# Three expert weight sets fetched ahead of the block table, with the transposed rows, the routing tables and the shared expert's gated rows in other regions

## The chip, the cores and the metric

One core of a Trainium2 chip runs the whole layer. The metric is the device time of one execution in microseconds. All tensors are float32.

## The reference

The layer is a mixer (Mamba-2 scan and Hyena convolution, merged by gates) followed by a mixture of experts, with 512 latent tokens of width 1024. The change lies in the mixture of experts: 64 experts of width 256, 6 for each token, and one shared expert.

```python
def swiglu(x, wg, wu, wd):
    return (jax.nn.silu(x @ wg) * (x @ wu)) @ wd

def moe(h, p):
    xf = h.reshape(b * l, d)
    idx, w = route(xf, p['router_w'], p['router_bias'])        # top 6 of 64, limited by groups
    routed = routed_experts(xf, idx, w, p['e_w_gate'], p['e_w_up'], p['e_w_down'])
    shared = swiglu(xf, p['sh_w_gate'], p['sh_w_up'], p['sh_w_down'])
    return (routed + shared).reshape(b, l, d)
```

`routed_experts` sums, for each token, the outputs of its experts times their weights.

## The kernel before, in words

One SBUF tensor, the `arena`, holds everything; regions of it are named by their offset, and regions with different lives overlap. Semaphores are written by hand.

**Up to the experts.** The mixer ends with the output projection (L1744), four token tiles of 128 rows. Each tile is normalised and modulated into `h2`, stored to DRAM (`h2_dram`, SP, L1399), transposed into `h2T` by PE and ACT (L1122, L1136), and scored by the router (L1130). `route_dve` picks the 6 experts. Then PE makes the shared expert's gate and up rows from `h2T` (L1758, four steps, each counted on `s_shm`), and between them the sums that the routing tables need (`ranks_pe`, `order_pe`). DVE works out the tables: `order_dve` (L1154) gives each expert a place in the order of processing, `arank`, and `slots_dve` places each token row.

**Blocks and pairs.** The rows of an expert are cut into blocks of 64. PE works on two blocks at a time, a pair: one in columns 0 to 63, one in 64 to 127. The experts are processed by rank. Before, expert 0 has rank 0 and expert 1 rank 1, whatever the router says, since their weights are fetched ahead; the other experts that have rows follow, in an order that deals experts with several blocks out between those with one. `ecol` (five columns, one row for each block or rank) is turned into `table` by PE (L1776) and DVE (L2274), and `s_brow` tells that it is ready: which set a block needs, in which slot it lies, which expert has which rank, and after which pair a slot is free.

**Slots.** The weights of an expert are 3 MB: gate and up 2 MB, down 1 MB. Rank a goes to slot a mod 5. Slots 0, 1 and 2 start at the ring of the earlier phases; slot 2 holds the shared expert's weights first. Slots 3 and 4 lie where the mixer's gates were; before, the first half of this stretch also holds `h2T`, followed by the routing tables, up to the start of the shared rows `shg`, which lie in slot 4.

**SP's order.** SP fetches ranks 0 and 1 while the last token tile is finished (L1396, L1403), then waits for the table (`s_brow`) and the shared gate-up (`s_shm`), fetches rank 3, waits for the shared output (`s_shy`), fetches ranks 2 and 4 (L1418 to L1425), and only then marks the sets as landed, in the order of ranks (`s_ready`, `s_dready`, L1426 to L1430). From there `stream` runs for each further rank a: wait until PE is done with rank a - 5 and fetch the gate-up of a; fetch the down weights of a - 2 in the same way; wait for the gate-up of a - 1 and mark it; wait for the down weights of a - 3 and mark them. All of it is one queue, in order.

**The loop on the other engines.** POOL gathers the rows of a pair from `h2_dram` into `xg` by an indirect DMA and adds the outputs of a pair to `y_dram` by another. PE transposes the rows (L1240), ACT copies them out (L1301). The first block of a pair takes its weights from the slot itself; for the second one ACT copies the gate-up (L1293, two halves) and DVE the down weights (L1297) into `gu_b` and `down_b`, so that PE can run both blocks side by side (L1256 and L1259, then L1279 and L1281). On PE the gate-up of pair p is followed by the transposes of the hidden rows of pair p - 1 (L1271) and its down step. POOL clears half of `y_dram` beforehand, from the cleared tile `xg` (L1526 to L1529); ACT stores residual and shared output to the other half (L1977) once the shared output is added.

Of the kernel before, what the change touches and what calls it, by code (L numbers as in the profile page):

```python
# [11 lines left out]
ALU = mybir.AluOpType  # L12
# [7 lines left out]
P = 128  # L20
D = 1024
KD = D // P
L = 512
LT_ = L // P
# [10 lines left out]
E, TOPK, DE = 64, 6, 256  # L35
# [7 lines left out]
SLOTS, SLOT_LEN = 5, 3 * 2 * D  # L43
PRELOADED = 2
TWO_PI = 6.283185307179586
# [65 lines left out]
def build(nc, d):  # L111

    with ExitStack() as ctx:
# [46 lines left out]
        phase_at = fixed.at  # L160
# [100 lines left out]
        assert r.at <= phase_at  # L261
        h2T = r.take(KD, L)
        scores = r.take(LT_, E)
# [21 lines left out]
        rank = r.take(LT_, E)  # L285
        over_b = r.take(LT_, E)
        dest = r.take(LT_, E)
# [21 lines left out]
        small_f = r.take(4)  # L309
        assert r.at <= phase_at + 2 * KD * L, r.at  # L310
        r = Region(phase_at + 2 * KD * L)
        shg = r.take(2, L)
        onehot = r.take(LT_, TOPK, E)
# [3 lines left out]
        xg = r.take(2, D)  # L317
        row_mark = Region(r.at).take(2, TOPK, P)
        xgT = r.take(2, KD, P)
# [834 lines left out]
        def order_dve(dve, link):  # L1154
# [20 lines left out]
            link(V.scalar_tensor_tensor(arank, active, -1000.0, turn[:, 0], ALU.mult, ALU.add))  # L1175
            link(V.tensor_scalar(arank, arank, 1001.0 + PRELOADED, None, ALU.add))
            for a in range(PRELOADED):
                last = V.memset(arank[:, a:a + 1], a + 1.0)
            link(last)
# [150 lines left out]
        def _(sp):  # L1330
# [71 lines left out]

            load_gu(1, 1)  # L1403
            load_down(1, 1)

# [8 lines left out]
            sp.wait_ge(s_brow, 2)  # L1414
            sp.wait_ge(s_shm, 4)
            sp.sem_inc(s_pseen, 1)
            active_n = nc.sync.value_load(nstep[0:1, 1:2], min_val=TOPK, max_val=E)
            for a in (3, 2, 4):  # L1418
                if a == 2:

                    sp.wait_ge(s_shy, 2 * LT_)
                    sp.sem_inc(s_pseen, 1)
                e = expert_at(a)
                load_gu(a, e)
                load_down(a, e)  # L1425
# [55 lines left out]
        def _(pool):  # L1481
# [43 lines left out]

            nc.gpsimd.memset(xg, 0.0).then_inc(s_xz, 1)  # L1526
            pool.wait_ge(s_xz, 1)
            for t in range(LT_):
                pool.dma_start(y_dram[L + t * P:L + (t + 1) * P, :], xg[:, 0]).then_inc(s_yz, 16)  # L1529
            pool.wait_ge(s_tok, 1)  # L1530
            pool.wait_ge(s_h2st, 16 * LT_)
            pool.wait_ge(s_yz, 16 * LT_)

# [305 lines left out]
        def _(act):  # L1839
# [102 lines left out]
            for t in range(LT_ + 1):  # L1942
                if t >= 1:
                    h2T_act(act, t - 1)
                if t < LT_:
                    act.wait_ge(s_x1, 4 * t + 4)
                    if t >= 1:
                        act.wait_ge(s_ss, SS2 + t)
                    nc.scalar.activation(squares2, x1[:, t], ACT.Square,
                                         accum_out=small[:, 16 + t:17 + t]).then_inc(s_ss, 1)  # L1950
                    act.wait_ge(s_rs, RS2 + 2 * t + 1)
                    nc.scalar.activation(small[:, 32 + t:33 + t], small[:, 24 + t:25 + t],
                                         ACT.Sqrt).then_inc(s_rs, 1)
                if t >= 1:
                    scores_act(act, t - 1)
            for f in range(2):
                act.wait_ge(s_shm, f + 1)
                nc.scalar.activation(shg[:, f, :], bank(f), ACT.Silu).then_inc(s_sha, 1)
# [12 lines left out]
            act.wait_ge(s_ready, ready)  # L1971
            act.wait_ge(s_h2st, 16 * LT_)
            for half in range(2):
# [430 lines left out]
```

## Time and profile before

| what | before |
|---|---|
| time, median of 3 runs | 1690.12 us (1686.37 to 1690.6) |
| the profiled execution, its own time | 1687.44 us |
| its span | 1685.6 us |
| mean granted TensorE clock | 0.957 |
| PE busy | 1528.6 us (91%) |
| DVE busy | 682.6 us (40%) |
| ACT busy | 463.9 us (28%) |
| POOL busy | 311.5 us (18%) |
| weights of experts, gate-up and down | 53 fetches of 2048 KB, 53 of 1024 KB |
| DMA in the chain that ended last | 20%, of it `arena<-in_w_down` 16% |

All times below are microseconds from the start of the span of this execution. A busy share over the span is a mean over stages with different limits; the expert loop is read from its own stretches. The granted clock is a share of TensorE's 2.4 GHz. In rows of order in time, the first number is the start, the second the duration, and the bracket at the end tells how long the engine had been idle and what released it. SPq is SP's queue: its rows are DMA issues, not landings.

### The profile page before, as it was taken

Reading aid. Unit: us, or ns where it says so; the run is one execution under the profiler, and the core shown is the slowest. Engines: PE = TensorE matmul, PEld = TensorE weight load, DVE = VectorE, ACT = ScalarE, POOL = GpSimd, SP = SyncE. Lnnn points to the kernel's source line nnn. Section 1 sums busy time; section 2 is a strip of 40 time slices with the busy share of each in tenths; the row PEclk is TensorE's granted clock in tenths of the full one; section 3 lists DMA queues with packets and bytes.
Section 4 is the critical chain, followed back from the end, with each engine's and each line's share of the span. In section 5 each row is a group of like instructions: output and inputs, shape, how many; then the busy total and the mean of one; then the engine's idle time right before and its main releaser. Section 6 shows DMA issues by size and latency. Waiting matters only on the chain.

```text
span 1685.6 us, 21500 instructions
## 1 busy us (share of the span) xinstructions
PE 1528.6 (91%) x6407; PEld 887.9 (53%) x6408; DVE 682.6 (40%) x1064; ACT 463.9 (28%) x584; POOL 311.5 (18%) x270
## 2 busy tenths in 40 slices
PE   5999899987999999999899988969999999999892
PEld 2655666554444588876588878533333333333330
DVE  1221155772322366662568745752222222222223
ACT  3333114223112121210232103014444333433331
POOL 0000044530001134331000210011222222223221
PEclk9999999798999999999999999989999999999996
DMA  8101102002122100000545642268999999999964
GB/s 343 71 29 47 50 0 100 1 1 109 50 75 81 56 7 13 13 1 25 212 175 189 269 187 87 113 243 317 377 333 395 353 365 376 372 369 366 365 220 154
DMA packets 47004, 291.25 MB, mean 173 GB/s; under 512 B 10239, under 2 KB 13383, under 8 KB 24296
## 3 DMA queue, kind: packets, MB, share of 16 engines
q1 hardware_dynamic: 31240, 259.04, 39.4%
q0 software_dynamic: 12816, 27.30, 6.6%
q10 hardware_dynamic: 2896, 4.20, 0.8%
q8 instruction: 34, 0.56, 0.1%
q14 instruction: 18, 0.15, 0.0%
HBM read 280.01 MB, written 29.88 MB: 184 GB/s over the span
## 4 chain that ended last, share of the span: by engine, by line
PE 24%; DMA 20%; DVE 5%; SPq 4%; issue 3%; ACT 1%; POOL 1%; ACTq 0%; DVEq 0%; POOLq 0%
DMA arena<-in_w_down 16%; PE ps L1037 8%; SPq L1409 3%; PE ps L1744 3%; PE ps L1256 3%; PE ps L1279 2%; PE ps L1040 2%; DMA token_outputs<-arena 1%; PE ps L918 1%; DMA arena<-in_w_in 1%; PE ps L1002 1%; PE ps L1758 1%; DMA arena<-h_rows,arena 1%; PE ps L1784 1%; DVE arena L1089 1%
## 5 line engine op out<-in xcount | busy, mean ns | idle before, releaser
L1256 PE MATMUL ps<-arena 128*64 x656 | 296.3, 606 | 21.6 <-ACT arena L1301 13.6
L1259 PE MATMUL ps<-arena 128*64 128x512 f32 x656 | 296.4, 606 | 0.0
L593 PE MATMUL ps<-arena 128*128 128x512 f32 (+1 forms) x736 | 290.9, 551 | 0.0
L1293 ACT COPY arena<-arena 128x2048 f32 x82 | 155.0, 1902 | 345.0 <-PE ps L1259 199.8
L593 PEld LDWEIGHTS ps<-arena 128*128 128x128 f32 x736 | 138.8, 192 | 136.7 <-issue 133.0
L1256 PEld LDWEIGHTS ps<-arena 128*64 128x64 f32 x656 | 89.4, 139 | 218.5 <-issue 218.5
L1279 PE MATMUL ps<-arena 128*64 x328 | 151.7, 606 | 0.0
L1281 PE MATMUL ps<-arena 128*64 128x512 f32 x328 | 151.7, 606 | 0.0
L1571 POOL DMA_INDIRECT token_outputs<-arena x41 | 71.5, 1744 | 340.6 <-DMA token_outputs<-arena 137.8
L918 PE MATMUL ps<-arena 128*128 128x256 f32 x512 | 119.9, 395 | 9.1 <-DVE arena L955 9.0
L918 PEld LDWEIGHTS ps<-arena 128*128 128x128 f32 x512 | 100.9, 199 | 27.6 <-DVE arena L955 8.7
L665 DVE SCALAR_TENSOR_TENSOR arena<-ps,arena 128x511 f32<-128x511 f32 (+1 forms) x46 | 31.8, 691 | 205.2 <-ACT arena L637 205.2
L1259 PEld LDWEIGHTS ps<-arena 128*64 128x64 f32 x656 | 89.4, 139 | 0.0
L1279 PEld LDWEIGHTS ps<-arena 128*64 128x64 f32 x328 | 42.1, 138 | 78.9 <-issue 78.9
L637 ACT ACTIVATE arena<-ps,arena 128x512 f32<-128x512 f32 (+1 forms) x46 | 33.5, 731 | 178.8 <-PE ps L593 176.5
L2300 DVE COPY arena<-ps 128x256 f32<-128x256 f32 x41 | 17.4, 424 | 155.7 <-PE ps L1271 155.7
L1297 DVE COPY arena<-arena 128x2048 f32 x41 | 50.3, 1228 | 73.9 <-SPq L1460 48.5
L2304 DVE TENSOR_TENSOR arena<-ps,arena 128x512 f32<-128x512 f32 x41 | 28.4, 691 | 109.0 <-PE ps L1281 109.0
L908 POOL TENSOR_TENSOR arena<-arena 128x1024 f32<-128x1024 f32 x8 | 18.8, 2347 | 277.0 <-DVE arena L903 277.0
L715 POOL TENSOR_TENSOR arena<-arena 128x1024 f32<-128x1024 f32 x10 | 19.0, 1899 | 229.4 <-ACT arena L655 182.6
L786 PE MATMUL ps<-arena 128*128 128x256 f32 x256 | 58.1, 380 | 1.7 <-ACT arena L793 1.7
L1744 PE MATMUL ps<-arena 128*128 128x256 f32 x256 | 58.0, 387 | 0.6 <-issue 0.6
(344 smaller groups left out, 2312.8 us busy)
## 6 DMA issues: line engine op xcount, KB each, us to landing
arena<-in_w_gu SPq DMA_DIRECT2D x53, 2048.0 KB, 13.1
arena<-in_w_down SPq DMA_DIRECT2D x53, 1024.0 KB, 13.9
arena<-in_w_in SPq DMA_DIRECT2D x30, 1024.0 KB, 4.7
arena<-in_ada SPq DMA_DIRECT2D x24, 1024.0 KB, 4.8
arena<-in_w_hy_out SPq DMA_DIRECT2D x4, 1024.0 KB, 4.8
arena<-in_w_ssm_out SPq DMA_DIRECT2D x4, 1024.0 KB, 4.8
arena<-in_w_o SPq DMA_DIRECT2D x4, 1024.0 KB, 5.4
arena<-token_outputs SPq DMA_DIRECT2D x8, 512.0 KB, 6.6
```

Source lines behind the costliest of these rows:

```text
L593: mm = nc.tensor.matmul(bank(g % 4)[:, 0:n], ring[:, item % RING, k, c * P:(c + 1) * P], hT[:, k, t0:t0 + n], start=(k == 0), stop=(k == K ...
L786: mm = nc.tensor.matmul(bank(3)[:, 0:W_CHUNK], hT[:, k, c * P:(c + 1) * P], ring[:, (AT_Z + q) % RING, k, :], start=(k == 0), stop=(k == K ...
L918: mm = nc.tensor.matmul(bank(4 + 2 * ft + par)[:, cs * HQ:(cs + 1) * HQ], dft_f[:, cs, a, ft * P:(ft + 1) * P], src[:, a, :], start=(h == ...
L1037: mm = nc.tensor.matmul(bank(4 + n % 4), t_parts[:, n % 2, a, k], parts[b][k // 2][:, k % 2], start=(k == 0 and a + b == 0), stop=(k == KD ...
L1256: nc.tensor.matmul(bank(u)[0:HB, :], xgT[:, u, k, 0:HB], arena[:, bass.ds(off + (ring_at + k * 2 * DE), 2 * DE)], start=(k == 0), stop=(k ...
L1259: mm = nc.tensor.matmul(bank(u)[HB:P, :], xgT[:, u, k, HB:P], gu_b[:, k, :], start=(k == 0), stop=(k == KD - 1))
L1279: nc.tensor.matmul(bank(5 + half)[0:HB, :], hhT[:, u, f, 0:HB], arena[:, bass.ds(off + at, 512)], start=(f == 0), stop=(f == 1))
L1281: mm = nc.tensor.matmul(bank(5 + half)[HB:P, :], hhT[:, u, f, HB:P], down_b[:, f, cs], start=(f == 0), stop=(f == 1))
L1293: return nc.scalar.copy(gu_b.rearrange("p k n -> p (k n)")[:, half * n:(half + 1) * n], arena[:, bass.ds(off + (ring_at + half * n), n)])
L1409: return nc.sync.value_load(row, min_val=min_val, max_val=max_val)
L1571: nc.gpsimd.indirect_dma_start(out=y_dram, out_offset=bass.IndirectOffsetOnAxis(ap=idx_s[:, u], axis=0), in_=yo[:, u], in_offset=None, bou ...
L1744: mm = nc.tensor.matmul(bank(n % 4)[:, 0:W_CHUNK], mergedT[:, k, t * P:(t + 1) * P], ring[:, (AT_WO + j) % RING, k, :], start=(k == 0), st ...
```

## The change

The number of sets fetched ahead goes from 2 to 3, and the third, expert 2, gets rank 3, so slot 3. `h2T` moves to the region behind the residual where the gathered rows come later; the routing tables move to slot 4 alone; the shared rows move to the region of `h2`, which ACT may write only when `h2` is stored; the markers of rows move behind `h2`; POOL clears half of `y_dram` from the smaller tile `sg` with eight stores instead of four. `over_b`, which nothing used, is gone. SP no longer waits for the shared gate-up; ACT's first copy into `gu_b`, which overlaps the shared rows now, waits for the shared output.

```diff
-PRELOADED = 2
+PRELOADED = 3
+PRELOADED_RANK = (0, 1, 3)
...
-        h2T = r.take(KD, L)
+        h2T = Region(after_x1).take(KD, L)
+        r = Region(phase_at + SLOT_LEN)
...
-        r = Region(phase_at + 2 * KD * L)
-        shg = r.take(2, L)
+        shg = Region(h2_at).take(2, L)
...
-        row_mark = Region(r.at).take(2, TOPK, P)
+        row_mark = Region(h2_at + LT_ * D).take(2, TOPK, P)
...
-            link(V.tensor_scalar(arank, arank, 1001.0 + PRELOADED, None, ALU.add))
+            link(V.tensor_scalar(big, turn[:, 0], 0.5, None, ALU.is_gt))
+            link(V.scalar_tensor_tensor(arank, arank, 1003.0, big, ALU.add, ALU.add))
             for a in range(PRELOADED):
-                last = V.memset(arank[:, a:a + 1], a + 1.0)
+                last = V.memset(arank[:, a:a + 1], PRELOADED_RANK[a] + 1.0)
...
-            load_gu(1, 1)
-            load_down(1, 1)
+            for a in range(1, PRELOADED):
+                load_gu(PRELOADED_RANK[a], a)
+                load_down(PRELOADED_RANK[a], a)
...
             sp.wait_ge(s_brow, 2)
-            sp.wait_ge(s_shm, 4)
...
-            for a in (3, 2, 4):
+            for a in (4, 2):
                 if a == 2:
                     sp.wait_ge(s_shy, 2 * LT_)
...
-            nc.gpsimd.memset(xg, 0.0).then_inc(s_xz, 1)
+            nc.gpsimd.memset(sg, 0.0).then_inc(s_xz, 1)
             for t in range(LT_):
-                pool.dma_start(y_dram[L + t * P:L + (t + 1) * P, :], xg[:, 0]).then_inc(s_yz, 16)
+                for half in range(2):
+                    pool.dma_start(y_dram[L + t * P:L + (t + 1) * P, half * 512:(half + 1) * 512],
+                                   sg.rearrange("p u n -> p (u n)")).then_inc(s_yz, 16)
...
-            pool.wait_ge(s_yz, 16 * LT_)
+            pool.wait_ge(s_yz, 32 * LT_)
...
+            act.wait_ge(s_h2st, 16 * LT_)
             for f in range(2):
                 act.wait_ge(s_shm, f + 1)
...
             act.wait_ge(s_ready, ready)
-            act.wait_ge(s_h2st, 16 * LT_)
+            act.wait_ge(s_shy, 2 * LT_)
```

With the counts of the reference's router, the order of ranks 0 to 13 goes as follows (expert, and its blocks counted through):

| rank | before | changed |
|---|---|---|
| 0, 1 | 0 (none), 1 (0-1) | 0 (none), 1 (0-1) |
| 2, 3 | 5 (2-5), 2 (6) | 5 (2-5), 2 (6) |
| 4, 5 | 12 (7-8), 6 (9) | 6 (7), 12 (8-9) |
| 6, 7 | 7 (10), 26 (11-13) | 7 (10), 8 (11) |
| 8, 9 | 8 (14), 9 (15) | 26 (12-14), 9 (15) |
| 10, 11 | 27 (16-18), 10 (19) | 10 (16), 27 (17-19) |
| 12, 13 | 11 (20), 31 (21-22) | 11 (20), 13 (21) |

From rank 30 on (block 46) the two orders are mostly alike.

On SP, from the last tile's store to the marking of the sets, the order before is this (names in brackets are the semaphores waited for; TENSOR_LOAD reads an entry of the table):

```order
L1399 DMA h_rows<-arena 128x1024 [waits h2_ready]
L1400 DMA arena<-in_final_g 128x1024
L1384 DMA arena<-in_w_gu 128x4096
L1389 DMA arena<-in_w_down 128x2048
L1417 TENSOR_LOAD arena [waits block_row_ready,shared_hidden_summed]
...
L1384 DMA arena<-in_w_gu 128x4096
...
L1409 TENSOR_LOAD arena [waits shared_output_summed]
...
L1384 DMA arena<-in_w_gu 128x4096
...
L1384 DMA arena<-in_w_gu 128x4096
```

and this with the change:

```order
L1399 DMA h_rows<-arena 128x1024 [waits h2_ready]
L1400 DMA arena<-in_final_g 128x1024
L1384 DMA arena<-in_w_gu 128x4096
L1389 DMA arena<-in_w_down 128x2048
L1384 DMA arena<-in_w_gu 128x4096
L1389 DMA arena<-in_w_down 128x2048
L1417 TENSOR_LOAD arena [waits block_row_ready]
...
L1384 DMA arena<-in_w_gu 128x4096
...
L1410 TENSOR_LOAD arena [waits shared_output_summed]
...
L1384 DMA arena<-in_w_gu 128x4096
```

One fetch has moved ahead of the table, and one, not two, is left behind the shared output.

On ACT, the shared expert's gates and the first copies of the loop before:

```order
L1958 ACT_TABLE_LOAD
L1958 ACTIVATE arena<-ps 128x512 [waits shared_hidden_summed] x2
L1961 TENSOR_LOAD arena [waits block_row_ready]
...
L1293 ISA [waits h2_stored,gate_ups_ready]
L1293 COPY arena<-arena 128x2048
```

and with the change:

```order
L1961 ACT_TABLE_LOAD [waits shared_hidden_summed]
L1961 ACTIVATE arena<-ps 128x512 [waits h2_stored]
L1961 ACTIVATE arena<-ps 128x512 [waits shared_hidden_summed]
L1964 TENSOR_LOAD arena [waits block_row_ready]
...
L1293 ISA [waits shared_output_summed,gate_ups_ready]
L1293 COPY arena<-arena 128x2048
```

The wait for the stored rows has moved up to the gates, and the copy waits for the shared output in its place.

## Rows read from the trace of the kernel before

**Rows 1.** Stretches: window, length, busy PE, PEld, DVE, ACT, POOL, clock, DMA share, GB/s.

```profile
1200.00:1250.00 50.00, 49.84 (x246) 18.54 (x244) 14.40 (x21) 21.19 (x19) 13.00 (x16) 1.00 0.92 347
...
1300.00:1350.00 50.00, 46.24 (x228) 17.20 (x224) 14.07 (x21) 19.96 (x16) 13.88 (x16) 1.00 1.00 357
```

**Rows 2.** The chain that ended last, in order of time: start, length, what.

```profile
1254.59 13.66 DMA arena<-in_w_down
...
1610.53 14.98 DMA arena<-in_w_down
```

**Rows 3.** Waits of PE and of SP, 1140 to 1650 us: total, times, longest.

```profile
PE ps L1256 <- ACT arena L1301: 13.6, 7, 5.1
PE ps L1271 <- DVE arena L1307: 8.4, 5, 3.4
...
SPq L1443 <- PE ps L1259: 32.2, 6, 7.5
```

**Rows 4.** Order of time on SP, around the table and the shared output.

```profile
1109.30 0.36 SPq L1384 DMA_DIRECT2D arena<-in_w_gu  x1
...
1121.40 0.33 SPq L1384 DMA_DIRECT2D arena<-in_w_gu  x1
...
1123.01 0.33 SPq L1384 DMA_DIRECT2D arena<-in_w_gu  x1
1123.53 0.46 SPq L1389 DMA_DIRECT2D arena<-in_w_down  x1
1146.57 0.33 SPq L1384 DMA_DIRECT2D arena<-in_w_gu  x1
```

**Rows 5.** Order of time on ACT, then on PE, at the start of the loop.

```profile
1124.33 1.90 ACT L1293 COPY arena<-arena 128x2048 f32 x1 [46.96 <-SPq L1428]
...
1127.94 1.00 ACT L1301 COPY arena<-ps 128x1024 f32<-128x1024 f32 x1
...
1130.60 1.11 PE L1256 MATMUL ps<-arena 128*64 x1 [7.29 <-SPq L1428]
```

**Rows 6.** Order of time on PE (hidden rows behind pairs 8, 10), then on SP.

```profile
1233.56 0.44 PE L1271 MATMUL ps<-arena 128*128 128x128 f32 x2
...
1257.19 0.44 PE L1271 MATMUL ps<-arena 128*128 128x128 f32 x2
...
1245.82 0.34 SPq L1384 DMA_DIRECT2D arena<-in_w_gu  x1
...
1259.40 0.33 SPq L1384 DMA_DIRECT2D arena<-in_w_gu  x1
...
1607.89 0.33 SPq L1384 DMA_DIRECT2D arena<-in_w_gu  x1
```

**Rows 7.** Stretches of 2 us at the last slot wait.

```profile
1242.00:1244.00 2.00, 2.00 (x12) 0.70 (x10) 0.00 (x0) 1.74 (x1) 1.45 (x2) 1.00 0.13 49
1244.00:1246.00 2.00, 2.00 (x13) 0.81 (x10) 0.03 (x1) 0.47 (x2) 1.14 (x3) 1.00 0.22 27
1246.00:1248.00 2.00, 2.00 (x14) 1.05 (x14) 0.39 (x1) 2.00 (x2) 0.47 (x2) 1.00 0.76 162
```

**Rows 8.** DVE's last step on the ranks, PE's wait behind it, POOL after its stores.

```profile
1076.87 0.20 DVE L1176 TENSOR_SCALAR arena<-arena 128x64 f32<-128x64 f32 x1
...
PE ps L1187 <- DVE arena L1182: 1.5, 1, 1.5
...
1100.58 0.18 POOL L1546 COPY arena<-arena 128x1 int32<-128x1 int32 x1 [119.23 <-DVE arena L2231]
```

**Rows 9.** Full queues (a stretch), the same DVE operation then and later, gate-up landings (median).

```profile
1060.00:1064.00 4.00, 4.00 (x9) 1.59 (x8) 3.52 (x21) 0.46 (x1) 0.00 (x0) 0.92 0.95 403
...
1063.25 0.56 DVE L2191 TENSOR_TENSOR arena<-arena 128x384 f32<-128x384 f32 x1
...
1068.57 0.56 DVE L2191 TENSOR_TENSOR arena<-arena 128x384 f32<-128x384 f32 x1
...
arena<-in_w_gu SPq DMA_DIRECT2D x53, 2048.0 KB, 13.1
```

More of the change, by code:

```diff
@@ L285, in build @@
         rank = r.take(LT_, E)
-        over_b = r.take(LT_, E)
         dest = r.take(LT_, E)
@@ L309, in build @@
         small_f = r.take(4)
-        assert r.at <= phase_at + 2 * KD * L, r.at
-        r = Region(phase_at + 2 * KD * L)
-        shg = r.take(2, L)
+        shg = Region(h2_at).take(2, L)
         onehot = r.take(LT_, TOPK, E)
```

## The prediction

> **What bounds the kernel now.** I read the busy time by stretches first, then the chain of waits, then the waits by engine, and last the order of time on SP, ACT and PE around the start of the expert loop.
>
> The change touches the time from about 1052 us on, where the weights of the first experts are fetched, the routing tables are made, and the loop over pairs of blocks runs. In that loop PE and the 16 DMA engines are close rivals. PE is at 49.8 of 50 us in the first stretch shown and at 46.2 in the other, while the DMA share rises from 0.92 to 1.00 [rows 1]. So the early loop belongs to PE, and the later one to DMA. The chain of waits says where it turns: from 1254.59 to 1610.53 us it has 19 rows of one kind, a landing of down weights [rows 2]. PE's waits from 1140 to 1650 us are 13.6 us behind ACT's copies of rows and 8.4 us behind the gated hidden rows [rows 3]; I take both as waits for weights that had not landed, since those copies and rows stand behind the copies of the weights.
>
> There is a third fact, and it decides most here. SP waits for PE 6 times, 32.2 us in all, before it can issue a gate-up fetch [rows 3]: five slots hold the weights, and a slot is free only when PE has done the last block of the set that lies in it. The last such wait ends at 1245.82 us [rows 6]. From there to 1607.89 us 37 more gate-ups are issued, 362.07 / 37 = 9.8 us for a set of 3 MB: that is the pace of the DMA-bound part. Whatever the queue did before 1245.82 us is forgotten there, since it ran empty: its share is 0.13, 0.22 and 0.76 in the three stretches of 2 us from 1242 us [rows 7].
>
> The order of the sets follows from the router. Counted by running the reference's router on its inputs, expert 0 has no row, expert 1 has 121 (two blocks of 64), expert 2 has 16 (one block); 81 blocks in all, thus 41 pairs, and 52 experts with rows. Expert 0 is fetched all the same: 53 sets, before and after.
>
> **The change part by part.**
>
> *Fetch of a third set.* Expert 2's set is issued some 55 us earlier, and two sets instead of three are left when the table is ready. Before, the fetches at 1109.30, 1121.40 and 1123.01 us fill ranks 3, 2 and 4, and the next, rank 5, is issued at 1146.57 us when all have landed [rows 4]. After it, rank 4 takes the place of 1109.30 us, rank 2 stays at 1121.40 us, nothing follows, and rank 5 can go out about 10 us sooner. By itself I cost this at nothing: ranks 7, 8 and 9 go into slots that PE frees with pairs 2, 3 and 4, so the queue gets ahead and then waits at the slots. What hides it is PE, fully busy there [rows 1]; nothing more is gained than an earlier idle queue.
>
> *Start of the loop.* SP marks the sets as landed only after its last fetch is issued. Before, it issues two sets behind the shared output, at 1121.40 and 1123.53 us (last half); ACT's first copy starts at 1124.33 us, released by SP, and PE's first gate-up at 1130.60 us, after 7.29 us of idling [rows 4, 5]. With one set there, SP is done 1.6 us sooner (1123.01 - 1121.40). ACT, with two copies of 1.90 us and one of 1.00 us [rows 5], and then PE come 1.6 us sooner. The wait that the change adds on ACT, for the shared output, ends when SP's does (1121.40 us), ahead of SP's marks: nothing. Queued behind it on ACT are these copies and the stores of the first sums, which wait for the shared output anyway. Were that cover gone, each us of it would cost one.
>
> *DVE.* One operation on 128x64 and a one-column memset more stand on the routing chain: 0.26 us (a step like that of 0.20 us with its gap) and 0.04 us [rows 8]. PE waits 1.5 us for DVE at its end [rows 8], so I charge 0.3 us.
>
> *POOL.* Eight stores of half the size instead of four, and a smaller memset. POOL then idles 119 us until the tables come [rows 8]: nothing, and at worst some 1 us of DMA time that no one waits for.
>
> *Moved regions.* The transposed rows now lie where the gathered rows come later; the gather waits for the token table, which already comes after the last reader. The SP wait for the shared gate-up goes; the table comes later than it anyway. Nothing, both ways. The wait of ACT's first shared gate for the stored rows is long met.
>
> *The order.* This is the side effect that I take for the largest term. Expert 2 leaves the list of the others, and experts with one and with several blocks are dealt out anew. In most places a single block now comes ahead of a set with several. Rank 10, with blocks 16 to 18 before, has block 16 alone after: its slot is free after pair 8's gate-up (PE's next step at 1233.56 us) and not after pair 9's. It is this slot that rank 15 waits for until 1245.82 us [rows 6]. So the gap in the queue at 1242 us closes: (0.87 + 0.78 + 0.24) x 2 us = 3.8 us by share; by bytes (49, 27 and 162 GB/s against the 403 of a full queue) it would be 4.8 us [rows 7, 9]. That is the upper end. The lower: rank 17's slot is freed by pair 10 in both orders (1257.19 us, and it was issued at 1259.40 us [rows 6]), so if the queue runs empty there, about 1.9 us of lead are kept. Nothing excludes less, if a gap opens at a later slot, so 0 is the floor. I take 3.8, the measured share of the gap.
>
> Sum: -1.6 + 0.3 - 3.8 = -5.1 us, and I take off 0.3 us for a shorter gap at rank 17: -4.8 us. The profiled execution took 1687.44 us (span 1685.6); it would come to 1682.6. The median of the runs shown is 1690.12, 2.7 us above; there the forecast is 1685.3 us, 0.28% faster. About 0.3% (5.1 us) is what a measurement of this kernel can tell from no change.
>
> **The rivals.**
>
> *A: a whole set is gained.* If the loop is bound by DMA as such, 3 MB less to fetch in it give 9.8 us, and with 1.3 us at the start 11.1 us: 1679.0 us. For it speaks the share of 1.00 and 22.0 us of PE waits that it could eat up [rows 1, 3]. Against it: the queue still stands at the slots, and slots pass on PE's time only. The Trainium skill (Perfetto Trace Analysis, "Identifying Performance Opportunities") says that a kernel is generally improved at its most contended engine; read on the share, that favours this rival. Its page DMA: Bandwidth & Descriptors ("Specifications") puts HBM at some 358 GB/s for one core; an estimate from it for a set is 3.15 MB / 358 = 8.8 us, which would make this rival 1680.0. The trace agrees with that figure: 357 GB/s in the stretch of share 1.00 [rows 1].
>
> *B: the start alone.* The gap closes at rank 15 and opens as long at a later slot. Then -1.3 us: 1688.8 us. For it: a queue that is ahead meets the next slot sooner. Against it: rank 18's slot is freed by pair 10 as well, at 1257.19 us, and its fetch would come at 1259.40 + 9.8 us, 12 us later [rows 6], more than the lead that is in play.
>
> *C: slower.* The third fetch lengthens the full load on the queues from about 1065 to 1073 us, under the routing chain. If an engine's instruction fetch falls due in it and waits as long as a gate-up takes to land, 13.1 us at the median [rows 9], everything to the loop's start is late by that. The sum is then 13.1 - 4.8 = +8.3: 1698.4 us. It decides from the first such fetch on DVE or PE between 1064 and 1072 us, and any delay over 4.8 us makes the kernel slower. Against it: with the queues at a share of 0.95 the same DVE operation takes 0.56 us as 5 us later, when those fetches have landed [rows 9].
>
> *D: it does nothing.* If the marking of sets were not what holds the start, and the order no matter: 1690.1 us.
>
> **How the numbers follow.** The forecast case, 3.2 to 6.3 us gained, has a chance of 0.55, and 45% of it lies beyond 5.1 us. A has 0.15, B 0.16, C 0.10, D 0.04. Faster: 0.25 + 0.15 = 0.40. Same: 0.30 + 0.16 + 0.04 = 0.50. Slower: 0.10. The range goes from A, 1679.0, to 1690.5, which takes in B and D and leaves C out.
>
> **What would show it.** Right: three gate-up fetches before the table and two after; PE's first gate-up some 1.3 us earlier, against the shared output's end 1.6 us; rank 5 at about 1136 us; SP's waits for PE not fewer in time; rank 15 out by about 1237 us, no gap at 1242 us, and the last down weights landing 4 to 6 us earlier. Wrong: a gap of several us after 1245 us (B), a last landing 9 us or more earlier (A), DVE or PE idle between 1064 and 1080 us (C), or more than 53 gate-up fetches.

## The result, and the profile after

| comparison, each on its own chip | this, median us | before, median us | ratio, 95% interval | gain, us |
|---|---|---|---|---|
| the changed kernel, first | 1677.65 (4 runs) | 1690.36 (4 runs) | 0.9928 [0.9902, 0.9955] | 12.2 [7.6, 16.6] |
| again, `e4_all` | 1679.48 (6 runs) | 1687.82 (24 runs) | 0.9952 [0.9938, 0.9966] | 8.1 [5.7, 10.5] |
| again, `e12_all_again` | 1680.73 (11 runs) | 1686.60 (22 runs) | 0.9956 [0.9940, 0.9972] | 7.4 [4.7, 10.1] |

The gain column is 1 minus the ratio, times the median of before. The change makes the kernel faster, and by more than the 4.8 us of the forecast: 1677.65 us lies just below the range, which began at 1679.0. The two later comparisons, with more runs, put the gain at 8.1 and 7.4 us; taken off the 1690.12 us that the forecast started from, these times lie inside the range, and the lower ends of their intervals (5.7 and 4.7 us) come near the forecast.

The profiled execution took 1681.05 us (span 1679.1), 6.4 us less than that of before. The fetches of gate-up weights on SP, in order of time (ranks 1, 3, then 4 and 2 behind the table, 5, 9, 15 and the last):

```profile
1055.04 0.95 SPq L1384 DMA_DIRECT2D arena<-in_w_gu  x1
1056.83 0.65 SPq L1384 DMA_DIRECT2D arena<-in_w_gu  x1
...
1111.73 0.35 SPq L1384 DMA_DIRECT2D arena<-in_w_gu  x1
...
1123.72 0.33 SPq L1384 DMA_DIRECT2D arena<-in_w_gu  x1
1139.76 0.33 SPq L1384 DMA_DIRECT2D arena<-in_w_gu  x1
...
1179.20 0.33 SPq L1384 DMA_DIRECT2D arena<-in_w_gu  x1
...
1240.86 0.34 SPq L1384 DMA_DIRECT2D arena<-in_w_gu  x1
...
1604.11 0.33 SPq L1384 DMA_DIRECT2D arena<-in_w_gu  x1
```

PE's first gate-up, with its idle time:

```profile
1131.22 1.11 PE L1256 MATMUL ps<-arena 128*64 x1 [5.59 <-issue]
```

The work ahead of the loop ended 2.3 us later in this execution (the fetch behind the shared output goes out at 1123.72, not 1121.40 us [rows 4]), so times are best read from that fetch on. PE's first gate-up comes 7.50 us behind it; before it was 9.20. Rank 5 is 16.04 us behind it, before 25.17; rank 15 is 117.14 us behind it, before 124.42; the last gate-up 480.39, before 486.49 [rows 4 to 6]. Rank 9 is 55.48 us behind it, before 64.87, which is this row of the kernel before:

```profile
1186.27 0.33 SPq L1384 DMA_DIRECT2D arena<-in_w_gu  x1
```

Stretches of 2 us, with the columns of [rows 1]: the queue now runs empty earlier, where rank 7 waits for its slot, and the gap that stood at 1242 us [rows 7] is gone.

```profile
1154.00:1156.00 2.00, 2.00 (x12) 0.71 (x10) 0.81 (x2) 0.00 (x0) 0.00 (x0) 1.00 0.00 0
1156.00:1158.00 2.00, 2.00 (x12) 0.74 (x10) 0.89 (x1) 0.00 (x0) 1.37 (x1) 1.00 0.01 4
...
1242.00:1244.00 2.00, 2.00 (x12) 0.72 (x10) 0.00 (x0) 1.50 (x1) 1.69 (x2) 1.00 1.06 377
1244.00:1246.00 2.00, 2.00 (x16) 1.10 (x12) 0.42 (x1) 0.96 (x1) 1.25 (x2) 1.00 0.96 393
```

The waits of PE, then of SP's queue, 1140 to 1650 us (total, times, longest):

```profile
PE ps L1240 <- DMA arena<-h_rows,arena: 10.6, 11, 2.2
PE ps L1256 <- ACT arena L1301: 8.2, 4, 4.6
PE ps L1271 <- DVE arena L1307: 6.1, 3, 3.4
...
SPq L1443 <- PE ps L1259: 21.6, 3, 12.6
```

Against [rows 3], the two kinds of wait that the prediction read as waits for weights have fallen from 22.0 to 14.3 us. In both kernels 5.6 us of them are the loop's first such wait (2.2 us) and its last (3.4 us), which `e16_less_late`, below, keeps at the same length with fewer weights to fetch; the rest falls from 16.4 to 8.7 us. The wait for gathered rows has come to 10.6 us; in the kernel before it was

```profile
PE ps L1240 <- DMA arena<-h_rows,arena: 3.6, 5, 1.4
```

SP waits for slots 10.6 us less. The chain that ended last shows the same turn. Where before it was one landing of down weights after the other [rows 2], there is a stretch of POOL's scatters, each waiting for the one before it (three rows of it):

```profile
1314.12 12.48 DMA token_outputs<-arena
...
1327.65 12.35 DMA token_outputs<-arena
...
1340.97 10.93 DMA token_outputs<-arena
```

### The profile page after: what moved, and what is told of

Same layout as the page of the kernel before. It is cut to its first block, busy times and chain, and to the rows that moved or that the text cites. A ratio compares the mean times of both kernels' runs of the same rounds, so it can differ in the third digit from the quotient of the medians.

```text
span 1679.1 us, 21500 instructions
## 1 busy us (share of the span) xinstructions
PE 1524.0 (91%) x6407; PEld 884.8 (53%) x6408; DVE 683.3 (41%) x1066; ACT 464.9 (28%) x584; POOL 310.8 (19%) x274
## 4 chain that ended last, share of the span: by engine, by line
DMA 23%; PE 23%; DVE 5%; issue 3%; ACT 1%; SPq 1%; POOL 1%; ACTq 0%; POOLq 0%; DVEq 0%
DMA token_outputs<-arena 18%; PE ps L1036 8%; PE ps L1746 3%; PE ps L1256 3%; DMA arena<-in_w_down 3%; PE ps L1279 2%; PE ps L1039 2%; PE ps L917 1%; DMA arena<-in_w_in 1%; PE ps L1001 1%; PE ps L1760 1%; DMA arena<-in_w_gu 1%; DMA arena<-h_rows,arena 1%; PE ps L1786 1%; DVE arena L1088 1%
## 5 line engine op out<-in xcount | busy, mean ns | idle before, releaser
L1256 PE MATMUL ps<-arena 128*64 x656 | 293.2, 600 | 14.3 <-ACT arena L1301 8.2
L592 PE MATMUL ps<-arena 128*128 128x512 f32 (+1 forms) x736 | 295.0, 557 | 0.0
L1259 PE MATMUL ps<-arena 128*64 128x512 f32 x656 | 293.3, 600 | 0.0
L1281 PE MATMUL ps<-arena 128*64 128x512 f32 x328 | 150.2, 601 | 0.0
L1279 PE MATMUL ps<-arena 128*64 x328 | 150.2, 601 | 0.0
L917 PE MATMUL ps<-arena 128*128 128x256 f32 x512 | 119.9, 395 | 9.1 <-DVE arena L954 9.1
L785 PE MATMUL ps<-arena 128*128 128x256 f32 x256 | 58.1, 380 | 1.7 <-ACT arena L792 1.7
L1069 ACT CAST tile_parts<-arena 128x1024 fp32r<-128x1024 f32 x26 | 27.2, 1051 | 113.6 <-PE ps L1036 84.7
```

The lines of the kernel that those rows point to most:

```text
L592: mm = nc.tensor.matmul(bank(g % 4)[:, 0:n], ring[:, item % RING, k, c * P:(c + 1) * P], hT[:, k, t0:t0 + n], start=(k == 0), stop=(k == K ...
L785: mm = nc.tensor.matmul(bank(3)[:, 0:W_CHUNK], hT[:, k, c * P:(c + 1) * P], ring[:, (AT_Z + q) % RING, k, :], start=(k == 0), stop=(k == K ...
L917: mm = nc.tensor.matmul(bank(4 + 2 * ft + par)[:, cs * HQ:(cs + 1) * HQ], dft_f[:, cs, a, ft * P:(ft + 1) * P], src[:, a, :], start=(h == ...
L1256: nc.tensor.matmul(bank(u)[0:HB, :], xgT[:, u, k, 0:HB], arena[:, bass.ds(off + (ring_at + k * 2 * DE), 2 * DE)], start=(k == 0), stop=(k ...
L1259: mm = nc.tensor.matmul(bank(u)[HB:P, :], xgT[:, u, k, HB:P], gu_b[:, k, :], start=(k == 0), stop=(k == KD - 1))
L1279: nc.tensor.matmul(bank(5 + half)[0:HB, :], hhT[:, u, f, 0:HB], arena[:, bass.ds(off + at, 512)], start=(f == 0), stop=(f == 1))
```

## The experiments

All were timed beside the kernel before, five rounds each, in five groups, each on one chip: `e1` to `e4`, `e5` to `e8`, `e9` to `e12`, `e13` to `e15`, `e16` to `e18`; the third and the fifth group ran on the same chip. The gain is against the kernel before in that group. `e4_all` and `e12_all_again`, the changed kernel itself, stand in the table of the result.

| kernel | ratio, 95% interval | gain, us |
|---|---|---|
| `e1_regions` | 0.9986 [0.9970, 1.0002] | 2.4 [-0.3, 5.1] |
| `e18_regions_again` | 0.9999 [0.9982, 1.0015] | 0.2 [-2.5, 3.0] |
| `e2_fetch` | 0.9986 [0.9971, 1.0002] | 2.4 [-0.3, 4.9] |
| `e3_order` | 0.9960 [0.9947, 0.9974] | 6.8 [4.4, 8.9] |
| `e5_swap_back` | 0.9952 [0.9934, 0.9970] | 8.1 [5.1, 11.1] |
| `e6_swap_only` | 0.9971 [0.9957, 0.9986] | 4.9 [2.4, 7.3] |
| `e9_early_old` | 0.9971 [0.9955, 0.9986] | 4.9 [2.4, 7.6] |
| `e10_tail_old` | 0.9951 [0.9934, 0.9969] | 8.3 [5.2, 11.1] |
| `e7_single_first` | 0.9936 [0.9915, 0.9956] | 10.8 [7.4, 14.4] |
| `e8_mark_early` | 0.9934 [0.9913, 0.9954] | 11.1 [7.8, 14.7] |
| `e11_both` | 0.9955 [0.9937, 0.9973] | 7.6 [4.6, 10.6] |
| `e13_gather_first` | 0.9934 [0.9913, 0.9954] | 11.1 [7.8, 14.7] |
| `e14_before_gather` | 1.0001 [0.9984, 1.0019] | -0.2 [-3.2, 2.7] |
| `e15_three` | 0.9948 [0.9929, 0.9967] | 8.8 [5.6, 12.0] |
| `e16_less_late` | 0.9892 [0.9872, 0.9911] | 18.2 [15.0, 21.6] |
| `e17_less_early` | 0.9957 [0.9941, 0.9973] | 7.3 [4.6, 10.0] |

**The parts apart.** `e1_regions` is the changed kernel with the order, the fetches and SP's wait for the shared gate-up of before:

```diff
-            link(V.tensor_scalar(big, turn[:, 0], 0.5, None, ALU.is_gt))
-            link(V.scalar_tensor_tensor(arank, arank, 1003.0, big, ALU.add, ALU.add))
+            link(V.tensor_scalar(arank, arank, 1001.0 + PRELOADED, None, ALU.add))
...
-            for a in (4, 2):
+            for a in (3, 2, 4):
```

> The changed kernel with its regions, POOL stores and waits on ACT, but with the fetch of expert 2 behind the table as before and the order of the sets as before. Theory (the gain is the start of the loop and the gap at rank 15, the regions are worth nothing): as the kernel before, within 0.2%, about 1690 us; ACT's first copy comes 2.9 us behind the end of the shared output, and rank 15 waits for its slot until pair 9's gate-up. Rival (the regions or the smaller stores give what the prediction lacked): 3 to 8 us faster than before.

> e1 once more on another chip: the regions, POOL's stores and ACT's waits of the change, with the order and the late fetch of before. Theory (they cost and give nothing): a ratio of 0.999 to 1.001. Rival (they give some 2 us, as the middle of e1's interval had it): 0.998 to 0.999.

`e2_fetch` takes the fetch of the third set from the change as well, `e3_order` the order instead, `e4_all` both.

> As e1_regions, but with the third set fetched ahead; the order of the sets as before. (Expert 2 has rank 3 by itself with these inputs, so the table and the fetch agree.) Theory: only the start of the loop is gained, 1.7 us by the marks and up to 1 us by a shorter spell of the lower clock, so 1.3 to 2.8 us against e1_regions; the gap in the queue at rank 15 stays, since its slot is still freed by pair 9. Rival (a whole set is gained): 8 to 11 us faster than e1_regions, and no gap there.

> As e1_regions, but with the new order of the sets; the third fetch stays behind the table. Theory: the gap at rank 15 closes, since its slot is freed by pair 8: 3 to 5 us faster than e1_regions, with PE's first gate-up as in e1_regions. Rival (a whole set is gained by the fetch): within 1 us of e1_regions.

> The changed kernel once more, on the same chip as the three others. Theory: the sum of the gains of e2_fetch and e3_order over e1_regions, 5 to 8 us. Rival (a whole set): as e2_fetch. If its gain is 10 us or more and above the sum, a step is missing that needs both.

The regions, the eight stores and ACT's moved waits do nothing that can be told: 2.4 us with 0 in its interval, then 0.2. The third fetch with the old order (`e2_fetch`) is at the same 0.9986 as the kernel without it (`e1_regions`); the 1.3 to 2.8 us that I expected there for the start are not seen, and intervals of this width don't exclude them. The order alone gives 6.8 us against the kernel before and 4.4 us against `e1_regions`, which has the same regions; on top of the fetch (`e4_all` less `e2_fetch`) it gives 5.7 us. Each of the last two has some 3 us of uncertainty to either side. A whole set gained, rival A of the prediction, would have shown in `e2_fetch` as 8 to 11 us more than `e1_regions`.

Why 3 MB less to fetch count for so little is in the stretches from 30 to 60 us, and from 110 to 130 us, behind the last fetch at the shared output. Of the kernel before:

```profile
1151.40:1181.40 30.00, 29.77 (x148) 11.11 (x147) 8.65 (x13) 12.32 (x11) 6.97 (x9) 1.00 0.96 330
...
1231.40:1251.40 20.00, 19.98 (x102) 7.61 (x100) 5.23 (x8) 8.92 (x8) 4.40 (x7) 1.00 0.80 293
```

Of `e2_fetch`:

```profile
1151.44:1181.44 30.00, 29.75 (x147) 11.00 (x144) 9.59 (x14) 11.29 (x9) 8.72 (x11) 1.00 0.81 257
...
1231.44:1251.44 20.00, 19.96 (x101) 7.58 (x101) 6.86 (x10) 7.89 (x7) 4.88 (x6) 1.00 0.78 285
```

And the second of them of the changed kernel:

```profile
1233.72:1253.72 20.00, 20.00 (x100) 7.40 (x100) 6.52 (x10) 7.91 (x8) 3.75 (x5) 1.00 1.01 377
```

The set that was fetched ahead comes back as an emptier queue: 257 GB/s where it was 330, over 30 us (330 - 257) x 30 us = 2.2 of the 3.15 MB of a set. Where the rest is, these two stretches don't show; over the 168 us further down `e2_fetch` is 0.9 MB ahead of the kernel before. In the second stretch the old order leaves the gap, with or without the third fetch (293 and 285 GB/s); the new order fills it (377), which is (377 - 285) x 20 us = 1.8 MB.

**What bytes are worth, and where.** Both kernels are the changed one with part of the gate-up weights not fetched, so they don't compute the layer. In `e16_less_late` the edit is

```diff
-            def load_gu(slot, e):
+            def load_gu(slot, e, k=KD):
...
-                    load_gu(u, e)
+                    load_gu(u, e, KD * 3 // 4 if u == 0 and not isinstance(a, int) else KD)
```

and in `e17_less_early` the last line is

```diff
+                    load_gu(u, e, KD // 2 if isinstance(a, int) else KD)
```

> The changed kernel without the last quarter of the gate-up weights of ranks 10, 15, 20 ... 50: 0.5 MB less each, seven of them behind rank 18, 3.5 MB in all there. Theory (behind rank 18 the bytes set the time): 3.5 / 3.146 x 9.8 us = 10.9 us less to fetch, and 6 to 11 us faster than the changed kernel, as far as PE's stalls there reach. Rival (PE's own pace or POOL's chain sets it): at most 3 us faster.

> The changed kernel without the second half of the gate-up weights of ranks 5 to 9: 5 MB less, all before the queue is full for good. Theory (there the slots hold the queue, and bytes are worth nothing, as for the third set): within 1.5 us of the changed kernel. Rival (bytes count wherever they are): 5 / 3.146 x 9.8 = 15.6 us less to fetch, and 6 us or more faster.

Against `e12_all_again`, `e16_less_late` gains 18.2 - 7.4 = 10.8 us more, with some 4 us of uncertainty; its late bytes are worth 10.9 us at the late pace. Its rival, that PE's own pace or POOL's chain of scatters sets the time, is out with its 3 us. `e17_less_early` gains nothing more (7.3 against 7.4, with a like uncertainty), with 5 MB less, where bytes counted everywhere would have given 15.6 us. So a byte counts in full, within that uncertainty, behind about rank 18 (10.8 us / (7 x 0.524 MB) = 2.9 us for a MB; 2.3 if the cuts at ranks 10 and 15 are counted too), and for nothing that could be measured in ranks 5 to 9, where slots hold the queue. Of the waits read as waits for weights, `e16_less_late` keeps, between 1140 and 1650 us, the loop's first (2.2 us), its last (3.4 us) and one of 0.4 us:

```profile
PE ps L1240 <- DMA arena<-h_rows,arena: 8.8, 8, 2.0
PE ps L1271 <- DVE arena L1307: 3.8, 2, 3.4
PE ps L1256 <- ACT arena L1301: 2.2, 1, 2.2
```

This gives a measure for the early loop: what has been moved by a point where the queue is full for good. Stretches of 168 us, from 12 to 180 us behind the last fetch at the shared output, in `before`, `e2_fetch`, `e3_order`, the changed kernel and `e12_all_again`, one fence each:

```profile
1133.40:1301.40 168.00, 164.49 (x804) 61.27 (x802) 45.04 (x66) 69.86 (x56) 39.35 (x51) 0.99 0.95 357
```

```profile
1133.44:1301.44 168.00, 164.61 (x808) 61.64 (x806) 45.07 (x66) 71.45 (x57) 41.42 (x54) 1.00 0.92 344
```

```profile
1136.33:1304.33 168.00, 165.31 (x808) 61.90 (x806) 45.07 (x66) 69.97 (x56) 40.44 (x52) 0.99 0.97 369
```

```profile
1135.72:1303.72 168.00, 164.09 (x808) 61.62 (x806) 45.04 (x66) 71.58 (x57) 40.49 (x53) 1.00 0.95 351
```

```profile
1134.63:1302.63 168.00, 164.65 (x810) 61.83 (x808) 45.05 (x66) 71.95 (x57) 41.98 (x54) 1.00 0.95 356
```

GB/s x 168 us, plus 3.15 MB for a set fetched ahead, gives 60.0 MB before, 60.9 for the fetch alone, 62.0 for the order alone, 62.1 and 63.0 for both. At 2.9 us for a MB that is 2.8, 5.8, and 6.2 to 8.6 us ahead of before; timed were 2.4, 6.8, and 7.4 to 12.2. Each is one execution and counts gathers and scatters too. How much is in that, the same stretch of `e1_regions` and of `e9_early_old` (below) tells:

```profile
1138.18:1306.18 168.00, 162.18 (x792) 60.48 (x790) 43.47 (x65) 69.87 (x56) 39.34 (x52) 0.99 0.95 353
```

```profile
1135.85:1303.85 168.00, 164.33 (x810) 61.73 (x808) 45.07 (x66) 71.74 (x57) 41.65 (x53) 1.00 0.93 349
```

The first gives 59.3 MB where the kernel before, with the same order and fetches, gives 60.0; the second 61.8 where `e2_fetch`, with the same early order, gives 60.9. So the measure carries an error of 0.7 to 0.9 MB, 2 to 3 us: it agrees with the times, and can't prove them.

**The place of the order's gain.** `e5_swap_back` exchanges ranks 10 and 11 in the changed kernel, `e6_swap_only` does the opposite in `e2_fetch`; `e9_early_old` puts ranks 4 to 14 back, `e10_tail_old` ranks 21 to 28 and 38, 39. All do it by stores behind the last step on `arank`, for the router's result of these inputs alone:

```diff
+            last = V.memset(arank[:, 27:28], 10.0 + 1.0)
+            last = V.memset(arank[:, 10:11], 11.0 + 1.0)
             link(last)
```

> The changed kernel, with the experts of ranks 10 and 11 exchanged by hand: rank 10 has blocks 16 to 18 again, as before the change, rank 11 block 19. Theory (the order's gain is the slot of rank 10): rank 15 waits for pair 9 again and goes out about 6 us later than in the changed kernel against the start of the loop, the queue runs empty for some 4 us at that place, and the time is 3 to 5 us above that of the changed kernel (a ratio of about 0.998 where the changed kernel had 0.995). Rival (the order gains at several places, this slot is only one that shows): within 1.5 us of the changed kernel.

> The kernel e2_fetch (regions and third fetch ahead, order as before), with only the experts of ranks 10 and 11 exchanged, so that rank 10 has the single block 16. Theory (the slot of rank 10 is the order's gain): no wait at rank 15, and 3 to 5 us faster than e2_fetch had been, so a ratio to the kernel before of 0.996 or less. Rival (the whole order is needed): a ratio like that of e2_fetch, 0.9986, within 0.001.

> The changed kernel with the experts of ranks 4 to 14 put back into the order of before by hand; from rank 15 on the order of the change. Theory (the order's gain comes from the early ranks, where slots bind, though not from rank 10 alone): about 4 us slower than the changed kernel on the same chip, a ratio of about 0.9975 where that one has 0.995. Rival (the gain comes from the order behind rank 20, where PE waited for weights before and not after): within 1.5 us of the changed kernel.

> The changed kernel with the experts of ranks 21 to 28 and of 38 and 39 put back into the order of before by hand; the early ranks as the change has them. Theory (early ranks): within 1.5 us of the changed kernel. Rival (order behind rank 20): about 4 us slower than the changed kernel.

In `e5_swap_back` the gap is back, and rank 15 goes out 122 us behind the fetch at the shared output (117 in the changed kernel):

```profile
1244.00:1246.00 2.00, 2.00 (x12) 0.74 (x10) 0.21 (x1) 1.23 (x1) 1.81 (x2) 1.00 0.07 25
1246.00:1248.00 2.00, 2.00 (x10) 0.45 (x6) 0.00 (x0) 0.67 (x1) 1.14 (x2) 1.00 0.21 25
```

The time is that of the changed kernel all the same (8.1 us gained), against my theory of 3 to 5 us lost; an interval of 3 us to either side leaves room for part of it. In this one execution the lag didn't last: rank 15 is 4.9 us later than in the changed kernel, but rank 17, issued at

```profile
1261.11 0.33 SPq L1386 DMA_DIRECT2D arena<-in_w_gu  x1
```

is 134.8 us behind the fetch at the shared output (at 1126.34 us here), against 134.3 in the changed kernel. `e6_swap_only` gains 2.5 us over `e2_fetch`, `e9_early_old` loses 2.5 us against `e12_all_again`, neither more than its interval. Behind rank 20 the order does nothing that can be told (8.3 against 7.4). The pair on one chip says most: `e5_swap_back`, the whole change without rank 10's part, is 3.2 us (with some 3 us of uncertainty) ahead of `e6_swap_only`, the third fetch with rank 10's part alone. Were the gap at rank 15 the whole of the order's gain, it would be the other way round. So it points to the early ranks, several of them together, and not to rank 10 alone; which of them, and how much each, isn't shown.

**Two additions.** `e7_single_first` exchanges the experts of ranks 2 and 4, so that slot 2 is free one pair sooner; `e8_mark_early` lets SP mark two sets ahead of its last fetches; `e11_both` is both. Of `e8_mark_early`:

```diff
+            for a in range(2):
+                sp.wait_ge(s_gul[a], 16)
+                sp.sem_inc(s_ready, 1)
+                sp.wait_ge(s_dnl[a], 16)
+                sp.sem_inc(s_dready, 1)
             for a in (4, 2):
...
-            for a in range(SLOTS):
+            for a in range(2, SLOTS):
```

> The changed kernel with the experts of ranks 2 and 4 exchanged by hand: rank 2 has one block (block 2) and rank 4 four (blocks 4 to 7), so slot 2 is free after pair 1 and not after pair 2. In the changed kernel the queue stood empty from 1152 to 1160 us for this slot. Theory (an empty queue early in the loop is worth what stays of it at the last slot wait): rank 7 goes out some 7 us earlier, and as the next slot waits are by then short, 2 to 4 us faster than the changed kernel. Rival (the lead is lost at the next slot, as with the third fetch): within 1 us of the changed kernel, with a longer wait at rank 9 or a later one in its place.

> The changed kernel, with SP marking ranks 0 and 1 as landed before its fetches of ranks 4 and 2, so that ACT's first copy waits for the shared output alone and not for SP's issue behind it. Theory (what starts earlier ends earlier, since slots pass on PE's time): PE's first gate-up 1.5 to 2 us nearer to the end of the shared output than in the changed kernel (7.5 us there), and the time 1 to 2 us shorter. Rival (the end is set by the queue of the loop whatever PE does at the start): PE's first gate-up as early, the time within 0.5 us of the changed kernel.

> The changed kernel with both additions, the experts of ranks 2 and 4 exchanged and ranks 0 and 1 marked before the fetches of ranks 4 and 2. Theory (the start and the early slot are worth about 2 us each and add): 3 to 5 us faster than the changed kernel on the same chip. Rival (what is gained at either place is lost to the waits of PE for gathered rows): within 1.5 us of it, with those waits longer than the 10.6 us of the changed kernel.

> The changed kernel itself once more, as the mark for the other kernels of this chip: a ratio between the two that were measured, 0.9928 and 0.9952.

In `e8_mark_early` PE's first gate-up comes 5.63 us behind the last fetch (1133.51 - 1127.88) and not 7.50, as both theories had it. Each looked 3 us better than the change had been on other chips; together, beside the change on one chip, they are where it is (7.6 and 7.4 us), with waits for gathered rows of 9.7 us, no longer than the 10.6 of the change. Neither is shown to gain.

**The gathers.** PE's new waits are for gathered rows. POOL issues the gather of a pair behind a scatter that waits for the scatter before it; `e13_gather_first` turns that round in the changed kernel, `e14_before_gather` in the kernel before, and `e15_three` adds `e11_both` to the first:

```diff
...
+                    with pool.If(i * 2 + u + 1 < pairs_n):
+                        pool.wait_ge(s_xt, i * 2 + u + 3)
+                        pool.wait_ge(s_xg[u], i * 16 + 32)
...
+                        gather_rows(u).then_inc(s_xg[u], 16)
                     with pool.If(i * 2 + u < pairs_n):
...
-                        gather_rows(1 - u).then_inc(s_xg[1 - u], 16)
```

> The changed kernel with POOL's gather of pair p + 4 issued ahead of the scatter of pair p, not behind it. Theory (PE's waits for gathered rows, 10.6 us in the changed kernel, come from the gather standing in POOL's order behind a scatter that waits for the one before it): these waits fall below 3 us, and the time is 4 to 10 us shorter than the changed kernel's, a ratio of 0.990 to 0.993. Rival (the pace is that of the chain of scatters, 12 to 13 us each, or that of the weights, and one of them takes over): the waits for gathered rows go, others come in their place, and the time stays within 2 us of the changed kernel.

> The kernel before, with the gather ahead of the scatter as in e13. Theory (weights bound it there, gathers only 3.6 us): at most 3 us faster than the kernel before, a ratio of 0.998 to 1.000. Rival (the gather's place costs the same in both): as much faster as e13 is than the changed kernel.

> e13 with the two additions of e11 (experts of ranks 2 and 4 exchanged, ranks 0 and 1 marked early). Theory (the gathers hid what these gain): 2 to 4 us faster than e13. Rival (they gain nothing whatever the gathers do): within 1 us of e13.

The waits of PE in `e13_gather_first`, 1140 to 1650 us:

```profile
PE ps L1271 <- DVE arena L1307: 11.3, 6, 3.4
PE ps L1256 <- ACT arena L1301: 10.1, 6, 2.9
PE ps L1256 <- issue: 0.5, 2, 0.3
```

Not one wait for gathered rows is left, and the waits for weights have gone from 14.3 to 21.4 us. The time (11.1 us gained) is not shown to differ from the change, which was timed on other chips (7.4 to 12.2 us): it lies between the theory, 4 to 10 us more, and the rival, within 2 us, and decides neither. In the kernel before, the same edit does nothing that can be told (-0.2 us), and `e15_three` is no faster than `e13_gather_first`. The waits fit the rival's picture, PE waiting for the same bytes at another place; that this is the cause isn't shown.

## Why the prediction missed

- *The third fetch costs and gives nothing by itself*: right. It is the emptier queue at 30 to 60 us. Rival A fails, as `e2_fetch` shows, and the reason that I gave (slots pass on PE's time) fits `e17_less_early`; `e16_less_late` shows where it would have held.
- *The start, -1.6 us*: seen. PE's first gate-up is 1.7 us nearer to the shared output's end. As a time it wasn't told apart: `e2_fetch` holds it and gains 2.4 us with 0 in its interval.
- *DVE +0.3*: not told apart. PE's wait behind DVE, 1.5 us in [rows 8], is 1.8 us in the profiled execution of the change and 1.3 in that of `e4_all`, the same kernel.
- *POOL, regions, ACT's waits 0*: nothing against it; `e1_regions` is at 2.4 us with 0 in its interval, `e18_regions_again` at 0.2 us.
- *The order, -3.8 us, of which 0.3 were taken off again for rank 17*: this is the step that failed. I took one place, the gap in the queue at rank 15, for the whole term, and priced it by the share of idle engines. It measured 4.4 us (`e3_order` less `e1_regions`), 5.7 us (`e4_all` less `e2_fetch`) and 6.8 us against the kernel before: 1 to 3 us more by the middle values, though 3.5 us lies within the uncertainty of the first two. The place was wrong, or at least not the whole: `e5_swap_back` brought the gap back and lost nothing that could be measured. By the table of the orders four slots come free one pair sooner, and none later: those of ranks 4, 7, 10 and 13, which ranks 9, 12, 15 and 18 wait for. I priced the third alone, and my paragraph on the fetch still has rank 4's slot freed by pair 4, where with block 7 alone it is pair 3. That is seen in the trace: rank 9 goes out 55.48 us behind the fetch at the shared output, against 64.87 before; in `e2_fetch`, with the old order, it is 62.27, from 1121.44 to

```profile
1183.71 0.33 SPq L1383 DMA_DIRECT2D arena<-in_w_gu  x1
```

  What this lead is worth isn't shown: by rank 13 the two are level again in these executions (97.83 and 97.89 us). By bytes the filled stretch holds 1.8 MB, 5.3 us at 2.9 us for a MB, close to my upper end of 4.8 us; but since `e5_swap_back` lost nothing without it, that agreement is no proof. How the term spreads over ranks 4 to 14 stays open.
- *The range*: its lower end was rival A's price, and no case in it joined a larger order term with the first comparison's own error. That comparison has 4 runs to either side and an interval from 7.6 to 16.6 us; of its 12.2 us, 7.4 to 8.1 came again twice, and nothing shows a cause for the rest.
- *SP's waits for slots not fewer in time*: wrong, 32.2 fell to 21.6 us. It would have been right for the fetch alone; the order takes waits away. Of `e2_fetch`, then of `e3_order`, 1140 to 1650 us:

```profile
SPq L1442 <- PE ps L1258: 39.0, 6, 12.8
```

```profile
SPq L1443 <- PE ps L1259: 23.0, 5, 7.2
```

- *Rivals B and C*: neither shows. Behind 1242 us the queue moves 377 and 393 GB/s in the stretches above, and between 1055 and 1085 us PE waits at most 1.8 us at a time for another engine.
- *Rank 5 at about 1136, rank 15 by about 1237, the last landing 4 to 6 us earlier*: 1139.76 and 1240.86, with the loop's front 2.3 us later in this execution; the last gate-up is issued 6.1 us nearer to the shared output.

In the loop two regimes follow each other, the slots up to about rank 18 and the bytes behind it. The Trainium skill (Perfetto Trace Analysis, "Optimization Strategy") says that the most contended engine may change over time between regimes of a kernel, and that gaps are to be looked for in the regime of interest; the pair of `e16_less_late` and `e17_less_early` agrees, 10.8 us for 3.7 MB in the one and nothing for 5.2 MB in the other.

## What to carry to other kernels

Ask first what holds the queue. Where slots held it, 5 MB less to fetch gave nothing that could be measured, and a set fetched ahead only emptied the queue earlier; where the queue was full for good, each MB less was worth some 2.9 us. When an edit changes an order, go through the whole order and list every slot that comes free sooner, before pricing the one gap that is seen; then put single places back, and run that beside its own control. When an edit removes a wait of the fed engine and the time stays, look for the same total under another name, and before building on 2 or 3 us, time the parts on the same chip.

## What the runs showed that I had not expected

- In the loop PE is busy 491.58 us before and 486.19 after, for the same matmuls (2361 and 2360 records). The stretch from its first gate-up to its last hidden transpose, of before and of the changed kernel:

```profile
1130.60:1648.88 518.28, 491.58 (x2361) 182.67 (x2361) 137.60 (x201) 200.78 (x162) 132.83 (x161) 0.98 0.94 348
```

```profile
1131.22:1642.91 511.69, 486.19 (x2360) 180.89 (x2361) 137.95 (x201) 201.61 (x162) 130.91 (x161) 0.99 0.95 348
```

  Of the 6.6 us between the two, 5.4 lie in PE's busy time and 1.2 in its idle time. The granted clock is 0.98 before and 0.99 after, and 491.58 x 0.98 and 486.19 x 0.99 are both about 481 us: the longer busy time goes with the lower clock. A stall costs more than its length: behind the wait of 4.62 us that ended at 1563.30 us in the changed kernel, the granted clock is 0.50, the lower of its two levels, for some 4 us with PE busy:

```profile
1562.00:1564.00 2.00, 0.70 (x2) 0.30 (x4) 1.08 (x1) 1.35 (x3) 0.75 (x1) 0.50 0.93 393
1564.00:1566.00 2.00, 2.00 (x8) 0.58 (x6) 0.54 (x2) 0.00 (x0) 1.84 (x2) 0.50 0.96 403
1566.00:1568.00 2.00, 2.00 (x8) 0.64 (x6) 0.00 (x0) 0.00 (x0) 1.25 (x2) 0.51 0.97 289
1568.00:1570.00 2.00, 2.00 (x12) 0.64 (x10) 0.00 (x0) 0.62 (x1) 0.00 (x0) 1.00 0.98 356
```

- A full queue does not move the same bytes at all times: 357 GB/s in [rows 1], 403 in a stretch above. The estimate of 8.8 us for a set, which the prediction took from the HBM share of one core, is no floor. The Trainium skill (Perfetto Trace Analysis, "Roofline") says that a single active core can pull more than the 358 GB/s, up to some 435 of its 16 DMA engines; these rows agree.
- One execution says little about 5 us: the profiled run of `e2_fetch` took 1678.77 us with a median of 1685.21, that of `e1_regions` 1693.23 with 1683.40.
